# A layer kernel on eight cores: mask in steps, one set of down products moved, last copies on VectorE, squares by half banks

## The edit

Four things are changed. The mask of the second tile is made in 12 pieces instead of 7, beside (0,0) to (5,1) instead of (0,1) to (6,1), with the scan of 2048 keys in four parts that hand on the last rank; TensorE's `ties` moves from (2,0) to (1,1). The down products of group 19 (NF - 3), until now between the up units of groups 20 and 21, are run behind those of group 21, and their weight is loaded there. The four copies of the last unit's transposed exponentials go from ScalarE to VectorE, with a semaphore of their own. The final squares are made for each half of a tile, as soon as its products are done, and two sums are added.

```diff
--- before.py
+++ after.py
@@ -56,6 +56,8 @@
 
 FFN_UNITS = [(i, part) for i in range(NF + 1) for part in (0, 1, 2) if (i < NF if part < 2 else i > 0)]
 FFN_UNITS = [(i - 1, 2) if part == 2 else (i, part) for i, part in FFN_UNITS]
+FFN_UNITS.remove((NF - 3, 2))
+FFN_UNITS.insert(len(FFN_UNITS) - 2, (NF - 3, 2))
 NUNITS = UNIT_FF + len(FFN_UNITS)
 
 
@@ -168,7 +170,7 @@
             [(n, [P, HROWS], F32) for n in ("dgH", "rH", "oF")] +
             [(n, [P, 7 * HROWS], F32R) for n in ("qzK", "qzL")])
         final_norm = [sb(n, [P, 2], F32) for n in ("vF", "yF", "tF")]
-        final_sum, warm = sb("final_sum", [P, 2], F32), sb("warm", [P, 1], F32)
+        final_sum, warm = sb("final_sum", [P, 2, 2], F32), sb("warm", [P, 1], F32)
         csum, st = sb("csum", [P, 4], F32), sb("st", [P, 32], F32)
         wS, wabs, wsgn = [sb(n, [P, 3, H], F32) for n in ("wS", "wabs", "wsgn")]
         bits, chi, neg, vbits = [sb(n, [P, 3], U32) for n in ("bits", "chi", "neg", "vbits")]
@@ -234,8 +236,8 @@
         ht_full, ht_copied, hv_full, hd_ready = [sem(n) for n in ("ht_full", "ht_copied", "hv_full", "hd_ready")]
         ho_ready, hw_full, hw_hi, hw_lo = [sem(n) for n in ("ho_ready", "hw_full", "hw_hi", "hw_lo")]
         lq_full, ttr_done, nb_ready, exp_done = [sem(n) for n in ("lq_full", "ttr_done", "nb_ready", "exp_done")]
-        tr_full, pt_copied, pv_done, head_hi, head_lo = [
-            sem(n) for n in ("tr_full", "pt_copied", "pv_done", "head_hi", "head_lo")]
+        tr_full, pt_copied, pt_last, pv_done, head_hi, head_lo = [
+            sem(n) for n in ("tr_full", "pt_copied", "pt_last", "pv_done", "head_hi", "head_lo")]
         dg_ready, sums_copied, o_free = [sem(n) for n in ("dg_ready", "sums_copied", "o_free")]
 
         x1_ready, sq_ready, ss_used = sem("x1_ready"), sem("sq_ready"), sem("ss_used")
@@ -355,9 +357,9 @@
 
 
 
-        BESIDE = {(i, 1): [("mask", i)] for i in range(7)}
+        BESIDE = {(i // 2, i % 2): [("mask", i)] for i in range(12)}
         BESIDE.update({
-            (2, 0): [("ties",)],
+            (1, 1): [("ties",), ("mask", 3)],
             (7, 1): [("dist",)], (8, 0): [("halo_mask", 0)], (8, 1): [("halo_mask", 1), ("pool", 0)],
             (8, 2): [("halo_mask", 2)], (8, 3): [("halo_query",), ("pool", 1)], (9, 1): [("pool", 2)], (9, 3): [("pool", 3)], (10, 0): [("halo_logits",)], (10, 1): [("halo_max",)],
             (10, 2): [("halo_row",)], (10, 3): [("halo_rowmax",)], (11, 0): [("halo_back",)], (11, 1): [("halo_bias",)],
@@ -753,7 +755,7 @@
             lq, turns = Count(), Count()
             made = {}
             tr_kinds = []
-            tr_release = {"turn": pt_copied, "heads": head_lo, "sums": sums_copied}
+            tr_release = {"turn": pt_copied, "last_turn": pt_last, "heads": head_lo, "sums": sums_copied}
 
             def tr_slot(kind):
                 k = len(tr_kinds)
@@ -777,7 +779,7 @@
 
             def turn(n, q):
                 pe.wait_ge(exp_done, turns.up())
-                out = tr_slot("turn")
+                out = tr_slot("turn" if n < NUNIT - 1 else "last_turn")
                 for i in range(4):
                     k = q * 512 + i * P
                     ins = T.transpose(out[:, i * P:(i + 1) * P], prob_row(n)[:, k:k + P], ident[:])
@@ -788,7 +790,10 @@
                 g = n // 4
                 if n % 4 == 0 and q == 0 and g >= 2:
                     pe.wait_ge(o_free, g - 1)
-                pe.wait_ge(pt_copied, made[(n, q)])
+                if n < NUNIT - 1:
+                    pe.wait_ge(pt_copied, made[(n, q)])
+                else:
+                    pe.wait_ge(pt_last, q + 1)
                 out = o_banks(g)[:, n % 4]
                 for i in range(4):
                     t = 4 * q + i
@@ -872,7 +877,7 @@
                     for n, (w, g) in enumerate(((wl, gH), (wh, gL), (wh, gH))):
                         ins = T.matmul(down(s, part), g[:, i % 2, tokens], w[:, cols], start=False, stop=(i == NF - 1 and n == 2),
                                        skip_group_check=True)
-                    if i == NF - 1 and part:
+                    if i == NF - 1:
                         ins.then_inc(down_done, 1)
                 if i < NF - 1:
                     ins.then_inc(unit_done, 1)
@@ -899,8 +904,9 @@
                 if i == 1:
                     pe.wait_ge(vn_ready, 2)
                     residual(0, 1)
-                if i:
-                    down_products(i - 1)
+                if i and i != NF - 2:
+                    down_products(i - 1 if i < NF - 1 else NF - 3)
+            down_products(NF - 2)
             down_products(NF - 1)
         @block.scalar
         def _(act):
@@ -1119,12 +1125,13 @@
                              accum_out=lsum[:, (n // 4) % 2, n % 4, q:q + 1]).then_inc(exp_done, 1)
 
             def turn(n, q):
-                if ptc.n >= 4:
-                    act.wait_ge(pv_done, ptc.n - 3)
-                act.wait_ge(tr_full, tr.n + 1)
-                A.activation(pt[:, ptc.n % 4], ps[:, 4 + tr.n % 2], ACT.Copy).then_inc(pt_copied, 1)
+                if n < NUNIT - 1:
+                    if ptc.n >= 4:
+                        act.wait_ge(pv_done, ptc.n - 3)
+                    act.wait_ge(tr_full, tr.n + 1)
+                    A.activation(pt[:, ptc.n % 4], ps[:, 4 + tr.n % 2], ACT.Copy).then_inc(pt_copied, 1)
+                    ptc.up()
                 tr.up()
-                ptc.up()
                 if q + 1 < quads(n):
                     exponentials(n, q + 1)
                 elif n + 1 < NUNIT:
@@ -1191,14 +1198,16 @@
                 conv_input(i, 1)
                 gate_tanh(i)
                 gated_high(i)
-                if i:
+                if i and i < NF - 2:
                     used_unit(ffn_unit(i - 1, 2))
             A.activation(warm[:], ones[:, 0:1], ACT.Sqrt)
 
             def final_square(s):
-                act.wait_ge(down_done, s + 1)
-                A.activation(yo[:, s], ps[:, 4 + 2 * s:6 + 2 * s].rearrange("p b n -> p (b n)"), ACT.Square,
-                             accum_out=final_sum[:, s:s + 1]).then_inc(sq2_ready, 1)
+
+                for part in range(2):
+                    act.wait_ge(down_done, 2 * s + part + 1)
+                    A.activation(yo[:, s, columns(part)], down(s, part), ACT.Square, scale=DM ** -0.5,
+                                 accum_out=final_sum[:, s, part:part + 1]).then_inc(sq2_ready, 1)
 
             def final_root(s):
                 v, factor, _ = final_norm
@@ -1544,9 +1553,10 @@
 
             equals = (eqA, eqm, eqm)
 
-            def mask_rank(j):
-                n, eq = WIDTHS[j], equals[j]
-                link(V.tensor_tensor_scan(ranks[j][:, 0:n], eq[:, 0:n], eq[:, 0:n], 0.0, ALU.add, ALU.max))
+            def mask_rank(j, first=0, end=None):
+                rank, eq, keys = ranks[j], equals[j], slice(first, end or WIDTHS[j])
+                link(V.tensor_tensor_scan(rank[:, keys], eq[:, keys], eq[:, keys], rank[:, first - 1:first] if first else 0.0,
+                                          ALU.add, ALU.max))
 
             def mask_ties(j, keys):
                 link(V.scalar_tensor_tensor(tiem[:, keys], ranks[j][:, keys], need[:, j:j + 1], equals[j][:, keys], ALU.is_le, ALU.mult))
@@ -1575,20 +1585,22 @@
 
 
             def mask(i):
-                half = (i + 1) % 2
+                half = i % 2
                 keys = slice(half * KEYS[0], (half + 1) * KEYS[0])
                 if i == 0:
                     late_needs()
+                elif i == 1:
                     link(V.tensor_scalar(eqm[:], scB[:], value(1), None, ALU.is_equal))
-                    mask_rank(1)
-                elif i < 3:
+                elif i < 6:
+                    mask_rank(1, (i - 2) * 512, (i - 1) * 512)
+                elif i < 8:
                     mask_ties(1, keys)
-                elif i < 5:
+                elif i < 10:
                     mask_rest(1, keys)
                 else:
                     dve.wait_ge(dist_made, 2)
                     ins = mask_distance(1, keys)
-                    if i == 6:
+                    if i == 11:
                         ins.then_inc(d_ready, 1)
                     else:
                         link(ins)
@@ -1685,6 +1697,11 @@
             tr = Count()
 
             def turn(n, q):
+                if n == NUNIT - 1:
+                    k = turned[-1] - quads(n) + q
+                    dve.wait_ge(pv_done, k - 3)
+                    dve.wait_ge(tr_full, tr.n + 1)
+                    V.tensor_copy(pt[:, k % 4], ps[:, 4 + tr.n % 2]).then_inc(pt_last, 1)
                 tr.up()
 
             def out_heads(g):
@@ -1766,14 +1783,14 @@
                 taps(i, 1)
                 gate(i)
                 gated_low(i)
-                if i:
+                if i and i < NF - 2:
                     weight_lows(ffn_unit(i - 1, 2) + 1 + NHL)
 
             v, factor, t = final_norm
 
             def final_variance(s):
```

(4 more changed lines are left out.)

## What the kernel has to compute

```
h = RMSNorm(x);  q, c, q_idx, k_idx, w_idx, u = split(h @ W_in)
A: index scores -> the top 256 admissible keys of each query -> attention
   over those keys (8 heads, shared latent of 128, ALiBi penalty)
B: trailing means of u (windows 2, 4, 8, 16) - u, a linear map per group
x = x + concat(A, B) @ W_o
x = x + (silu(gate) * up) @ W_down,  where gate, up = split(causal conv of width 3 of RMSNorm(x) @ W_up)
y = RMSNorm(x)          # D_FF = 2816, all float32
```

## Where the time went without the edit

| what | us |
|---|---|
| median of 3 runs | 590.25 (587.9 to 590.53) |
| profiled execution, its own time | 591.24 |
| span of the slowest core in the profile (core 0) | 589.5 |
| spans of the 8 cores | 581.5 to 589.5 |
| TensorE busy (core 0) | 536.1 (91%) |
| VectorE busy | 417.7 (71%) |
| ScalarE busy | 336.6 (57%) |

### Profiler output for the unedited kernel

How to read it: one execution, slowest core, us unless ns; L and a number is a source line. 1 busy time by engine, 2 the same in 40 slices (tenths; PEclk the granted TensorE clock), 3 DMA queues, 4 the chain that set the end, 5 groups by cost and what they waited for, 6 DMA issues and landing times.

```text
span 589.5 us, 9753 instructions; the slowest of 8 cores (581.5 to 589.5 us)
## 1 busy us (share of the span) xinstructions
PE 536.1 (91%) x3643; PEld 463.0 (79%) x3643; DVE 417.7 (71%) x988; ACT 336.6 (57%) x624; POOL 73.6 (12%) x47
## 2 busy tenths in 40 slices
PE   2997997989989986999999998999999999999993
PEld 2997884656656664787887897999999999999982
DVE  3589668889999998667336414587777777777774
ACT  3465336779858753456567633556554655565553
POOL 1000000000000008300000000123313322331310
PEclk9998999899999999899999979999999999999997
DMA  7981040002111120000002000744655556555531
GB/s 239 317 293 72 1 142 37 1 0 73 38 36 37 37 73 0 2 1 1 1 1 73 37 1 7 217 136 152 193 199 181 178 179 208 171 188 185 182 106 72
DMA packets 18480, 59.92 MB, mean 102 GB/s; under 512 B 2816, under 2 KB 3840, under 8 KB 18304
## 3 DMA queue, kind: packets, MB, share of 16 engines
q1 hardware_dynamic: 18432, 59.29, 30.5%
HBM read 58.23 MB, written 1.05 MB: 101 GB/s over the span
## 4 chain that ended last, share of the span: by engine, by line
PE 60%; DVE 26%; DMA 5%; ACT 5%; issue 3%; SPq 1%; POOLq 0%; DVEq 0%; ACTq 0%
PE ps L873 10%; PE ps L506 9%; PE ps L507 9%; PE ps L508 9%; PE ps L795 6%; DVE junk L1405 5%; PE ps L783 4%; PE ps L596 2%; DMA xq<-in_xq 2%; DVE passed L1418 2%; PE ps L538 2%; DVE cnt L1421 2%; DVE junk L1408 2%; DVE prob L1651 1%; PE ps L633 1%
## 5 line engine op out<-in xcount | busy, mean ns | idle before, releaser
L506 PE MATMUL ps<-h2H,wL 128*128 128x260 f32 x352 | 100.4, 285 | 0.0
L507 PE MATMUL ps<-h2L,wH 128*128 128x260 f32 x352 | 99.8, 283 | 0.0
L508 PE MATMUL ps<-h2H,wH 128*128 128x260 f32 x352 | 99.1, 282 | 0.0
L918 ACT ACTIVATE wH<-wraw 128x1024 fp32r<-128x1024 f32 x74 | 77.5, 1054 | 23.1 <-PE ps L508 14.6
L478 POOL TENSOR_TENSOR wL<-wraw,wH 128x1024 fp32r<-128x1024 f32 x22 | 53.0, 2407 | 269.8 <-ACT wH L918 269.8
L1235 DVE TENSOR_TENSOR wL<-wraw,wH 128x1024 fp32r<-128x1024 f32 x52 | 65.4, 1258 | 23.1 <-ACT wH L918 23.1
L506 PEld LDWEIGHTS ps<-h2H,wL 128*128 128x128 f32 x352 | 66.2, 188 | 0.8
L507 PEld LDWEIGHTS ps<-h2L,wH 128*128 128x128 f32 x352 | 66.1, 188 | 0.8
L508 PEld LDWEIGHTS ps<-h2H,wH 128*128 128x128 f32 x352 | 66.4, 189 | 0.0
L538 PE MATMUL ps<-wckR,xraw 128*128 128x192 f32 x256 | 48.8, 349 | 14.0 <-DVE wckR L1256 10.4
L538 PEld LDWEIGHTS ps<-wckR,xraw 128*128 128x128 f32 x256 | 45.1, 204 | 14.2 <-issue 13.5
(11 more groups left out here) (301 smaller groups left out, 1166.8 us busy)
## 6 DMA issues: line engine op xcount, KB each, us to landing
wraw<-in_w_up SPq DMA_DIRECT2D x44, 512.0 KB, 4.6
wraw<-in_w_down SPq DMA_DIRECT2D x22, 512.0 KB, 3.9
xraw<-in_x_keys SPq DMA_DIRECT2D x16, 512.0 KB, 8.9
wraw<-in_w_in SPq DMA_DIRECT2D x12, 512.0 KB, 3.5
wraw<-in_w_o SPq DMA_DIRECT2D x8, 512.0 KB, 3.6
xq<-in_xq SPq DMA_DIRECT2D x1, 1168.0 KB, 14.0
y<-yo SPq DMA_DIRECT2D x4, 256.0 KB, 2.2
wckR<-in_w_ck SPq DMA_DIRECT2D x1, 768.0 KB, 7.6
```

Of the source, the lines that this page charges most:

```text
L506: T.matmul(out, aL, bH, start=start, stop=False)
L507: T.matmul(out, aH, bL, start=False, stop=False)
L508: return T.matmul(out, aH, bH, start=False, stop=stop)
L918: A.activation(part_hi(u), raw(u), ACT.Copy).then_inc(w_hi, 1)
```

## A guess before measuring

Three stretches were taken as bounds: the mask, the last group's copies and the tail. 4.0 + 0.7 + 2.2 + 1.1 = 8.0 us gave 582.3 us; with about one off, 583.3 us, range 579.5 to 587.2.

## Timing with the edit

The edit saved 1.2% of the run time.

The changed kernel takes 582.71 us (median of 4 runs, 582.01 to 584.03) against 590.39 us for the kernel before: ratio 0.988, 95% interval 0.985 to 0.991. The prediction said 583.3 us. In some executions of any kernel one die runs at a lower clock and the time is longer; the ratios are taken without these.

What follows compares the result with a forecast made beforehand.

Steps and rivals of the forecast that it cites:

- The mask: Second tile's mask on VectorE, cut into twelve pieces between the logits: 4.0 us back of 4.2 + 2.6 + 1.2 us.
- The clock's part: In the mask stretch: behind TensorE's wait the granted clock is 0.76 over 5 us, costing about 1.2 us.
- The copies: Last group's copies: one copy of 0.60 us stands between exponentials on the chain; about 0.7 us back.
- The moved down products: Tail: 2.74 us of products moved into TensorE's 3.6 us gap leave about 1.4 us; 2.2 us less.
- The clock and the squares: Ending: a short gap may keep the clock high, products and squares end sooner; 1.1 us of 1.85 and 0.4 arrives.
- The strongest way to the other side: ScalarE or VectorE queue bound in every mask step, last gate waiting for moved products and last weight: 591 us.

## Afterwards

### Why the total came out right, and which terms did not

The main cause of the 7.7 us (590.39 to 582.71 us, ratio 0.988) is the mask in steps. With the mask alone put back, the kernel took 590.25 us where the kernel before took 591.84 us beside it, ratio 0.997: 5.1 us more than with the whole change. The mask alone on the kernel before gave 3.7 us (2.4 to 5.0). The stretch in which it is made fell from a mean of 39.8 us to 35.0 us.

The forecast was 583.3 us, from a sum of four terms, 4.0 + 0.7 + 2.2 + 1.1 = 8.0 us, with about one taken off. The total held, and in part by luck: the mask gave 0.4 to 0.8 us more than forecast and the copies 0.7 us more, while the moved products gave 1.8 us less and the ending 0.8 us less. The four terms as measured add up to 6.5 to 6.9 us; the rest of the 7.7 us lies in waits that vary between cores and runs.

**The mask, forecast 4.0 us: right in kind, a little low; 4.4 us between the least of all cores, 4.75 between the means.** The forecast was that one block on VectorE, 4.76 us of it a scan, starved TensorE, first of the logits' bank and then of clock. After the change TensorE's wait for the reduction is 0.8 us in place of 4.2, and in the window from 235 to 240 us the granted clock is 1.00 (2.4 GHz) in place of 0.76. The forecast also counted on the 2.6 us of waits for exponentials; these stayed (2.8 us). With the pieces in steps but the scan whole, the stretch took 38.0 us on average: the cutting of the scan is worth 3.0 us, of which 2.2 us at full clock, and the rest of the taking apart 1.9 us (2.5 and 2.5 without two cores whose clock had fallen ahead of the scan too). VectorE became as tight as TensorE there, busy for 4.85 and 4.86 of 5 us, and the short waits that were forecast add up to 3.6 us on the slowest core.

The clock's part was read too small. The forecast put 1.2 us on it, from one window of 5 us on the slowest core. Over the whole stretch the granted clock was 0.96 on that core, but 0.91 or 0.92 on the seven others: 0.085 x 40 = 3.4 us of TensorE's full speed, against 1.7 us on the slowest. After, it is 1.00 on seven cores. How much of the 4.75 us is clock and how much is wait isn't taken apart here; with the scan whole, the one core whose clock fell once, behind the scan, took 1.5 us more than those where it held.

On the scan's length, the Trainium skill, "DVE: opcode table, instruction layouts, handler registers and perf-mode slots", section "Datapath and trigger behaviour", states that the built-in scan runs at half throughput. The trace agrees roughly: over the first tile's 1024 keys the scan took 2.29 us and the comparison with the ranks 1.28 us, 1.8 times less.

**The copies, forecast 0.7 us: the term was mis-sized; 1.4 us.** The step counted one copy of 0.60 us, the one on the chain of waits. But each of the last unit's copies stood on ScalarE before the next exponentials of 0.71 + 0.19 us, and TensorE's transposes waited for those twice, 0.6 us each; both waits are gone. With the copies alone put back both are there again, and the stretch at its best took 98.9 us again, against 97.5.

**The moved down products, forecast 2.2 us: this step failed; 0.4 us, up to 1.0 where weights come late.** The step was that twelve products, 2.74 us, moved behind the last up unit would fill most of a wait of 3.6 us. From group 19's `gL` to the last one it took 16.6 us on most cores before and up to 17.2 us on two, and 16.2 us on all after. With the move alone undone it took 16.7 us on average. The step had two errors.

- The wait before the change was read as 3.6 us, on the slowest core. It was 2.2 us on six of the eight and 2.8 us on one. On the two cores above 2.2 us the last weight landed 5.9 us behind its issue and so held up ScalarE; on the others it took 3.4 to 5.3 us. The wait on core 3 before:

```profile
PE ps L873 <- DVE gL L1761: 2.2, 1, 2.2
```

- The wait after was put at 1.4 us and is 1.8 us on six cores (1.5 and 1.4 us on two). On most cores the last gL came 4.8 us behind the last up product before and comes 7.1 us behind it after, so 2.3 us of the 2.74 us moved are taken back. Two things do it. The weight of the last group is now split behind the last up unit, inside the gate's chain; with its low part on GpSimd the wait fell by 0.4 us, which is what the forecast had put on this. And without down products between the up units of groups 20 and 21, VectorE falls behind, which the forecast left out: its last scaling starts 2.8 us behind the last up product, in place of 0.8. It doesn't wait for the moved products, though they end just then: with two of VectorE's low parts cut to an eighth it starts 1.4 us behind the last up product, while the moved products still run.

Part of that lateness is an overlap that the move made. GpSimd and VectorE now split two weights at once, and VectorE's part takes 2.48 to 2.57 us in place of 1.23, on each of the eight cores. With the move alone undone it took 1.23 us again. The changed kernel, then the kernel before, on core 3 (start, us):

```profile
554.04 2.40 POOL L480 TENSOR_TENSOR wL<-wraw,wH 128x1024 fp32r<-128x1024 f32 x1 [5.05 <-ACT wH L924]
...
555.04 2.48 DVE L1244 TENSOR_TENSOR wL<-wraw,wH 128x1024 fp32r<-128x1024 f32 x1 [0.74 <-ACT wH L924]
```

```profile
555.95 2.40 POOL L478 TENSOR_TENSOR wL<-wraw,wH 128x1024 fp32r<-128x1024 f32 x1 [6.13 <-ACT wH L918]
...
558.81 1.23 DVE L1235 TENSOR_TENSOR wL<-wraw,wH 128x1024 fp32r<-128x1024 f32 x1 [0.39 <-ACT wH L918]
```

With GpSimd's part cut to an eighth, VectorE's took 1.23 us and the last wait fell from 1.8 to 1.1 us. With VectorE's two low parts of those units cut to an eighth it fell to 0.5 us. So 0.7 us is the overlap, and VectorE's two low parts, with that overlap in them, come to 1.3 us. The Trainium skill, "SBUF — State Buffer", section "Who interferes with whom", states that a VectorE instruction with two inputs in SBUF contends with a GpSimd one that reads SBUF, and that the later one is blocked outright. The trace agrees with that rule: the low part starts at 555.04, GpSimd's ends at 556.44, and VectorE's ends 1.08 us after that, a little less than the 1.23 us it takes alone.

**The clock and the squares, forecast 1.1 us: too large; 0.3 us, and that is the squares'.** At full clock the last gL to the end of the outputs took 8.1 us before and 7.8 us after. The step had a short wait leave the clock high. With the low part of the last weight on GpSimd the wait was the 1.4 us that the forecast had, and the clock held on all eight cores. With 1.8 us it fell on three of eight (7.8 us where it held, 8.7 or 8.8 us where it fell). Before the change it had fallen on two, one of them the slowest core, from which the step was read: there the ending took 9.0 us, and 7.8 us with the clock held would have been 1.2 us. The term was too large as it was read from a core that was one of two.

The four means add up to 7.58 us. Of the 1.06 us between the attention and the last gL, only 0.4 us shows in the least of all cores; the rest are waits that only some cores had before, as TensorE's for the squares behind the output projection (1.9 to 3.0 us on three cores, 1.1 us on others) and the 3.6 us above. They vary from run to run: with one part of the change put back, this stretch's mean was 212.3 to 214.4 us, against 212.3 us for the whole change. So the agreement of 7.58 with 7.7 us is in part chance.

The strongest way to the other side was twofold: queues bound in every step of the mask, and a last gate waiting for the moved products, which hold its buffer. Neither happened: VectorE and TensorE are both busy for over 4.8 of 5 us in the mask, and on core 3 the moved products ended at 565.29, the gate at 568.76, and ScalarE's copy into the buffer began at 568.80.

### What to carry to other kernels

A long instruction on an engine that feeds the tight one costs more than its share of busy time: cut it into pieces no longer than what one step leaves free, and look at the clock behind the wait it made. Before filling a wait with moved work, read that wait and the clock behind it on all cores, not on the slowest alone, and follow what the moved work had been giving time to: here the gate's chain came later by 2.3 us of the 2.7 us moved. And when work moves, look at which instructions of VectorE and GpSimd will now lie side by side.

### What the runs showed of the hardware

- VectorE's instruction of two SBUF inputs was held by a GpSimd instruction that had begun before it, also where it was small itself: 128 columns took 1.53 us beside GpSimd and 0.29 us alone; a gate of 0.43 us took 1.94 us. Each ended 0.15 us less than its own time behind the end of GpSimd's. The profile counts the hold as busy time, so no wait shows it.
- The hold goes the other way too. In the kernel before, a product of GpSimd that otherwise takes 0.74 us took 4.73 us on each of the eight cores, as VectorE's scan had begun before it. No engine waited for GpSimd there. In the changed kernel one quarter of the scan, which takes 1.23 us alone, took 1.63 us, as an instruction of GpSimd had begun 0.12 us before it. The kernel before, core 3:

```profile
228.28 4.76 DVE L1549 TENSOR_TENSOR_SCAN rank<-eqm 128x2048 int16<-128x2048 uint8 x1
...
228.83 4.73 POOL L494 TENSOR_TENSOR p<-p,invc 128x260 f32<-128x260 f32 x1
233.64 0.74 POOL L495 TENSOR_TENSOR uT<-p,uT 128x260 f32<-128x260 f32 x1
```

- The granted clock of the last products did not fall on any of the 24 cores in the three kernels whose last wait was 1.4, 1.1 and 0.5 us; each had 7.8 us to the end. With 1.8 or 1.9 us it fell on 13 of 38 cores in five kernels, three in the changed kernel and none in the one with the whole scan. What decides this between cores with the same wait is open.
- The clock alone makes cores differ: the kernel with the whole scan had five cores at 37.1 us, one at 38.6 and two at 40.0 and 40.1 us in the same stretch with the same instructions. The granted clock held on the five, fell once on the one and twice on the two.
